# A decoder block on eight cores: attention items regrouped, halo tiles spread, convolution stores moved to another queue

## What was changed

Every unit becomes 8 items of two query blocks. The two heads of an item share one score tile of 128x1024 over two PSUM banks: one bias addition and one exponential an item. The score matmuls alternate between heads. There are 96 items in 48 groups; the sums of both items of the group before come in the middle of the projection steps. At the start of a head pair, the evacuation of the first sums comes one group later. Layer-norm tiles may fall on both items of a group. The 15 later halo tiles are spread over channel groups 2 to 7. SyncE issues the stores of the convolution.

```diff
 def unit_items(u):
+    nb = unit(u)[5]
+    return [divmod(2 * i, nb) for i in range(8)]
+
+def item_parts(u, idx):
     hp, g, s, dl, M, nb, KW = unit(u)
-    return [(c, [j for j in (j0, j0 + 1) if j <= nb]) for c in range(dl) for j0 in range(0, nb + 1, 2)]
+    c, b = unit_items(u)[idx]
+    if nb > 1:
+        return [(c, b, b, 0, 128), (c, b + 1, b, 128, 256), (c, b + 2, b + 1, 384, 128)]
+    return [(c + i, j, 0, 256 * i + 128 * j, 128) for i in range(2) for j in range(2)]
...
-NTMP, NP = 4, 8
+NTMP, NP = 2, 4
...
+        nstep = 4 * (KC - 2)
+        self.halo_step = {(2 + i * nstep // 15 // 4, i * nstep // 15 % 4): 17 + i for i in range(15)}
...
-        n = 17 + 4 * (c - 2) + tt
-        return n if c >= 2 and tt >= 0 and n < 32 else None
+        return self.halo_step.get((c, tt))
...
+        def store(m):
+            e.wait_ge(*tk.at("cv", m // 4, m % 4))
+            for k in range(2):
+                e.dma_start(out=self.s_d[CG * (2 * m + k):CG * (2 * m + k + 1)].rearrange("c f t -> f c t"),
...
         for c in range(2, KC):
             taps(c)
             spread(c)
+            for q in range(4):
+                store(4 * (c - 2) + q)
...
-        def store_and_add(c, q):
+        def add(c, q):
...
-                for k in range(2):
-                    e.dma_start(out=self.s_d[CG * (2 * m + k):CG * (2 * m + k + 1)].rearrange("c f t -> f c t"),
...
-        avail = [GROUPS[G][0] for G in range(5, 67) if G not in NORM_AT and G + 1 not in NORM_AT]
+        avail = [gi for G in range(3, 43) if G not in NORM_AT for gi in GROUPS[G]]
...
+        for c, j, b, col, n in item_parts(u, idx):
+            for h in range(2):
+                hs = slice(64 * h, 64 * h + 64)
+                ins = e.matmul(self.bank[2 + gi % 2 * 2 + h][:, col:col + n],
+                               self.kT[s][hs, c * KW + j * 128:c * KW + (j + 1) * 128],
+                               self.qT[s][hs, c * M + b * 128:c * M + b * 128 + n], start=True, stop=True)
+        ins.then_inc(*tk.inc("sc", gi))
...
     def p2_tensor(self, e):
...
-            for u, k in work[:-1]:
+            half = len(work) // 2
+            for u, k in work[:half]:
                 self.p2_proj(e, u, k)
-            for gi in before[:-1]:
+            for gi in before:
                 self.p2_pv(e, gi)
-            for u, k in work[-1:]:
+            for u, k in work[half:]:
                 self.p2_proj(e, u, k)
-            for gi in before[-1:]:
-                self.p2_pv(e, gi)
...
     def p2_scalar(self, e):
...
             self.p2_exp(e, group[0])
-            for u, k in work[:2]:
+            for u, k in work[:1]:
                 self.p2_evac_scalar(e, u, k)
             for gi in group[1:]:
                 self.p2_exp(e, gi)
-            for u, k in work[2:]:
+            for u, k in work[1:2]:
                 self.p2_evac_scalar(e, u, k)
...
-            if group[0] in self.ln_item:
-                self.ln_sigmoid(e, self.ln_item[group[0]])
+            for gi in group:
+                if gi in self.ln_item:
+                    self.ln_sigmoid(e, self.ln_item[gi])
+            for u, k in work[2:3]:
+                self.p2_evac_scalar(e, u, k)
             for hp, k in NORM_AT.get(G, ()):
-                if k < 6:
-                    self.norm_reciprocal(e, hp, k)
+                self.norm_reciprocal(e, hp, k)
+            for u, k in work[3:]:
+                self.p2_evac_scalar(e, u, k)
...
     def p2_vector(self, e):
...
+            e.scalar_tensor_tensor(out=self.tmp[gi % NTMP][:, :], in0=self.pst[1 + gi % 2][:, :], scalar=0.125,
+                                   in1=self.bias[u % 2][:, :, :].rearrange("p e n -> p (e n)"), op0=ALU.mult,
+                                   op1=ALU.add).then_inc(*tk.inc("stt", gi))
...
             for gi in GROUPS[G]:
                 stt(gi)
-            for u, k in work[:-1]:
+            half = len(work) // 2
+            for u, k in work[:half]:
                 self.p2_evac_vector(e, u, k)
+            for hp, k in NORM_AT.get(G - 1, ()):
+                self.norm_product(e, hp, k)
+            if G > 1 and opens_pair(G - 2):
+                for gi in GROUPS[G - 2]:
+                    evac_pv(gi)
...
+            if G > 0 and not opens_pair(G - 1):
+                for gi in GROUPS[G - 1]:
+                    evac_pv(gi)
+            for u, k in work[half:]:
+                self.p2_evac_vector(e, u, k)
```

More of the change, by code:

```diff
@@ L218 @@
     for k_ in range(8):
-        G_ = GROUP_OF[CLOSED_AT[(3 * hp_ + 2, k_ // 2 * 2 + 1)]] + 2
+        G_ = GROUP_OF[ITEM0[3 * hp_ + 2] + k_ // 2 * 2 + 1] + 2
         NORM_AT.setdefault(G_, []).append((hp_, k_))
@@ L451, in pA_sync @@
         e.dma_start(out=self.cmask[:, :], in_=self.cmask_d).then_inc(*tk.dma("cm", 0))
-        for n in range(6, 23):
+        for n in range(6, 22):
             self.pA_load(e, n)
@@ L458, in pA_sync @@
         spread(1)
+        def store(m):
+            e.wait_ge(*tk.at("cv", m // 4, m % 4))
+            for k in range(2):
+                e.dma_start(out=self.s_d[CG * (2 * m + k):CG * (2 * m + k + 1)].rearrange("c f t -> f c t"),
+                            in_=self.cst[m % 6][:, k * TP:(k + 1) * TP]
+                            ).then_inc(*tk.dma("sd", m % 6, m) if k else tk.dma("sd", m % 6, m, "first"))
         for c in range(2, KC):
@@ L464, in pA_sync @@
                             in_=self.bias_d[weight_row(0)]).then_inc(*tk.dma("bias", 0, 0))
+        for m in range(4 * (KC - 2), 4 * KC):
+            store(m)
         e.wait_ge(*tk.at("acc_sum"))
@@ L532, in pA_gpsimd @@
                 if c >= 3:
-                    store_and_add(c - 3, q)
+                    add(c - 3, q)
         for q in range(4):
-            store_and_add(KC - 1, q)
+            add(KC - 1, q)
     def pA_ht(self, n):
@@ L704, in pA_scalar @@
                 if n is not None:
-                    if n + 6 < 32:
-                        self.pA_load(e, n + 6)
+                    if n + 5 < 32:
+                        self.pA_load(e, n + 5)
                     square(n + 3)
@@ L861, in p2_tiles @@
         self.qT, self.kT, self.V = [[x, y] for x, y in zip(slot0, slot1)]
-        self.tmp = [A.alloc("tmp%d" % i, [128, 512], F32) for i in range(3)]
-        self.P = [A.alloc("P%d" % i, [128, 512], BF16) for i in range(6)]
+        self.tmp = [A.alloc("tmp%d" % i, [128, 1024], F32) for i in range(NTMP)]
+        self.P = [A.alloc("P%d" % i, [128, 2, 512], BF16) for i in range(2)]
         self.o_p4b = self.o_p4 + 32 * 1024
@@ L875, in p2_tiles @@
         self.lt2 = [over(nc, "lt2_0", [128, 512], F32, o_oT + 9216), A.alloc("lt2_1", [128, 512], F32)]
-        self.P += [A.alloc("P%d" % i, [128, 512], BF16) for i in range(6, NP)]
-        self.tmp += [A.alloc("tmp%d" % i, [128, 512], F32) for i in range(3, NTMP)]
+        self.P += [A.alloc("P%d" % i, [128, 2, 512], BF16) for i in range(2, NP)]
         self.sT = over(nc, "sT", [128, KC, T], BF16, self.o_wq + 2048)
@@ L981, in p2_sync @@
             if 2 <= u + 1 < NU:
-                e.wait_ge(*tk.at("stt", ITEM0[u] - 1, 1))
+                e.wait_ge(*tk.at("stt", ITEM0[u] - 1))
                 e.dma_start(out=self.bias[(u + 1) % 2][:, :, :].rearrange("p a b -> p (a b)"),
@@ L1008, in p2_sync @@
                     if k == 1:
-                        e.wait_ge(*tk.at("sc", ITEM0[NU - 1] - 1, 1))
+                        e.wait_ge(*tk.at("sc", ITEM0[NU - 1] - 1))
                     if k == 2:
@@ L1100, in p2_scores @@
         hp, g, s, dl, M, nb, KW = unit(u)
-        c, jl = unit_items(u)[idx]
         gi = ITEM0[u] + idx
@@ L1107, in p2_scores @@
             e.wait_ge(*tk.at(*evac_key(n - 3)))
[L1108 to L1121, removed]
+        if gi >= 2:
+            e.wait_ge(*tk.at("stt", gi - 2))
+        else:
+            e.wait_ge(*tk.at("u", KC - 1, -1))
+            e.wait_ge(*tk.at("cv", KC - 1, 3))
+        for c, j, b, col, n in item_parts(u, idx):
[5 more added lines that the diff above has]
+        ins.then_inc(*tk.inc("sc", gi))
     def p2_pv(self, e, gi):
@@ L1135, in p2_pv @@
             e.wait_ge(*tk.at(*evac_key(n - 3)))
[L1136 to L1155, removed]
-    def p2_wait_pv(self, e, gi):
[L1159 to L1165, removed]
+        e.wait_ge(*tk.at("exp", gi))
+        if gi >= 2:
+            e.wait_ge(*tk.at("acc", gi - 2))
+        parts = sorted(item_parts(u, idx), key=lambda part: -part[4])
+        for h in range(2):
+            for i, (c, j, b, col, n) in enumerate(parts):
+                at = h * 256 + (col // 256 * 128 if n == 128 else 0)
+                ins = e.matmul(self.bank[6 + gi % 2][:, at:at + n],
+                               self.V[s][:, c * (nb + 1) + j, h:h + 2, :].rearrange("p e d -> p (e d)"),
+                               self.P[gi % NP][:, h, col:col + n], start=(h == 0 and i == 0),
+                               stop=(h == 1 and i == len(parts) - 1))
+        ins.then_inc(*tk.inc("pv", gi))
```

(126 more changed lines are left out.)

8 lines of the change are left out of this document (1 added, 7 removed).

## The computation

```python
h = rms_norm(x, g_pre_mix)
q, k, v, glu_in, z_ga, z_gc = split(h @ w_in)
# three head groups of 8 heads, (window, dilation) = (128,1), (512,4), (2048,16):
# per residue class, 128-query blocks attend the previous and the current 128-key block
s = q @ k * 64**-0.5 + bias;  s = where(valid, s, -1e30)
lse = logsumexp(s);  o_g = exp(s - lse) @ v
o = sum_g softmax_over_groups(lse)[g] * o_g;  y_attn = o @ w_attn_out
u = (a + b) * sigmoid(gate);  u = depthwise_causal_conv(u, 31 taps) + b_dw
y_conv = silu(layer_norm(u)) @ w_conv_out + b_conv_out
x = x + rms_norm((sigmoid(z_ga) * y_attn + sigmoid(z_gc) * y_conv) @ w_mix_out)
x = x + rms_norm(swiglu(rms_norm(x)))
```

## Where the time went without the edit

| what | before |
|---|---|
| median of 3 runs | 1397.24 us (1396.83 to 1429.89) |
| profiled execution, its own time | 1394.07 us |
| span of its slowest core | 1392.5 us |
| PE / DVE / ACT / POOL busy | 1318.5 / 685.4 / 559.6 / 406.5 us |
| PE busy in 70 to 140 us | 57.33 of 70 us, granted clock 0.93 |
| PE busy in 140 to 210 us | 65.85 of 70 us, granted clock 1.00 |
| PE waits in 94 to 215 us | 9.7 (load of u), 2.4, 2.0, 1.6, 0.8 us |
| one score addition, 128x512 | 687 ns |
| one exponential, 128x512 | 624 ns |
| normalising product; copy into acc | 736 ns; 1049 ns |
| the three steps of one layer-norm sigmoid | 621, 726, 633 ns |

### Profiler output for the unedited kernel

One profiled execution on the slowest core, in us unless ns is written; L12 is line 12 of the kernel. 1 busy time (PEld: TensorE's weight loads), 2 busy tenths in 40 slices (PEclk: granted clock), 3 DMA queues, 4 the chain that ended last, 5 costly groups with the idle time before them and its releaser, 6 DMA issues.

```text
span 1392.5 us, 26410 instructions; the slowest of 8 cores (1385.0 to 1392.5 us)
## 1 busy us (share of the span) xinstructions
PE 1318.5 (95%) x9152; PEld 722.0 (52%) x9152; DVE 685.4 (49%) x972; ACT 559.6 (40%) x1087; POOL 406.5 (29%) x491
## 2 busy tenths in 40 slices
PE   3879999999899899989899999999999999999997
PEld 2445556666666666757444444544444444444443
DVE  4769983365566566467744444952222333111223
ACT  4635433376577577576721221731111332111111
POOL 3729994164155136042000000721100111000000
PEclk9989999999999999999999999999999999999999
DMA  9575542323224204174561112618844113444011
GB/s 243 181 188 158 135 136 55 79 67 81 47 52 121 51 23 113 40 129 108 150 136 21 26 16 68 205 32 152 154 76 86 48 46 72 77 77 78 16 61 61
DMA packets 59936, 127.52 MB, mean 92 GB/s; under 512 B 7184, under 2 KB 33824, under 8 KB 59680
## 3 DMA queue, kind: packets, MB, share of 16 engines
q0 software_dynamic: 24416, 56.14, 23.6%
q1 hardware_dynamic: 34096, 64.98, 14.1%
q10 hardware_dynamic: 1296, 4.72, 1.2%
HBM read 155.06 MB, written 22.63 MB: 128 GB/s over the span
## 4 chain that ended last, share of the span: by engine, by line
PE 82%; issue 4%; DVE 3%; ACT 3%; POOL 3%; DMA 3%; SPq 1%; DVEq 0%; ACTq 0%; POOLq 0%
PE ps L343 63%; PE ps L1756 8%; PE ps L1444 4%; PE ps L1146 2%; PE ps L1118 2%; DMA xin<-x_own 2%; POOL usum L505 1%; ACT lnd L1264 1%; DMA u<-u_d 1%; PE ps L1745 1%; DVE xsp L762 1%; SPq L442 1%; PE ps L1640 1%; DVE tmp L1336 1%; POOL stat L481 1%
## 5 line engine op out<-in xcount | busy, mean ns | idle before, releaser
L343 PE MATMUL ps<-h2T,wf 128*128 128x512 bf16 x1408 | 304.2, 379 | 0.0
L343 PEld LDWEIGHTS ps<-h2T,wf 128*128 128x128 bf16 x1408 | 137.8, 98 | 166.1
L343 PE MATMUL ps<-hT_own,wq 128*128 128x512 bf16 x768 | 184.9, 389 | 4.1 <-ACT qT L1206 3.3
L1806 DVE TENSOR_TENSOR aT<-sgf,ps 128x512 bf16<-128x512 f32 x88 | 60.5, 688 | 237.1 <-PE ps L343 237.1
L1773 ACT ACTIVATE sgf<-ps 128x512 f32<-128x512 f32 x88 | 52.7, 599 | 244.9 <-PE ps L343 244.9
L1756 PE MATMUL ps<-wf,aT 128*128 128x512 bf16 x660 | 144.1, 379 | 0.0
L1336 DVE SCALAR_TENSOR_TENSOR tmp<-ps,bias 128x256 f32<-128x256 f32 (+3 forms) x296 | 128.1, 496 | 6.8 <-PE ps L1118 5.1
L343 PE MATMUL ps<-hT_own,wglu 128*128 128x512 bf16 (+1 forms) x640 | 120.1, 342 | 6.9 <-DVE uT L782 4.4
L1226 ACT ACTIVATE P<-tmp 128x256 bf16<-128x256 f32 (+2 forms) x256 | 106.5, 466 | 43.8 <-DVE tmp L1336 43.6
L343 PEld LDWEIGHTS ps<-hT_own,wq 128*128 128x128 bf16 x768 | 71.7, 99 | 87.3 <-issue 17.6
L343 PE MATMUL ps<-hT_own,hT_halo 128*128 128x512 bf16 x512 | 116.4, 379 | 0.0
(11 more groups left out here) (150 smaller groups left out, 1823.5 us busy)
## 6 DMA issues: line engine op xcount, KB each, us to landing
wf<-w_f POOLq DMA_DIRECT2D x55, 512.0 KB, 6.5
wq<-w_qkv POOLq DMA_DIRECT2D x12, 768.0 KB, 8.4
xin<-x_own SPq DMA_DIRECT2D x16, 512.0 KB, 10.8
x<-x_own SPq DMA_DIRECT2D x16, 512.0 KB, 17.4
y<-x SPq DMA_DIRECT2D x15, 512.0 KB, 2.6
bias<-bias SPq DMA_DIRECT2D x12, 512.0 KB, 6.5
xin<-x_halo ACTq DMA_DIRECT2D x9, 512.0 KB, 5.7
u_d<-uT SPq DMA_DIRECT2D x8, 520.0 KB, 4.7
```

The lines of the kernel that those rows point to most:

```text
L343: ins = e.matmul(out, l, r, start=(start and i == 0), stop=(stop and i == len(pairs) - 1))
L1806: e.tensor_tensor(out=self.aT[:, j, qq * 512:(qq + 1) * 512], in0=self.sgf[n % 2][:, :], in1=self.bank[self.p6_pair(n) + 1][:, :], op=ALU. ...
```

## A guess before measuring

The prediction took TensorE, busy 95% of the span, to bound the kernel. Its terms summed as 6 (first stage) + 6 (heads) + 3 (switching) - 2 (ScalarE) = 13 us, giving 1384 us, range 1368 to 1400 us.

## Measured

Change in run time: -1.3%.

The changed kernel takes 1377.51 us (median of 4 runs, 1376.42 to 1380.35) against 1397.03 us before, measured beside it. The ratio is 0.9865, with a 95% interval of 0.9846 to 0.9885: 1.35% faster, 19.5 us. In some executions of any of these kernels the cores of one die show a lower granted clock and take longer; the ratios here leave those executions out.

What follows compares the result with a forecast made beforehand.

Steps and rivals of the forecast that it cites:

- The scores and the alternation of the heads: Attention stage: eight score matmuls took 0.33 us; alternating the two heads, which use different rows, may save 6 us.
- The switching of work: Attention stage: 48 groups instead of 76 save 3 us of switching on TensorE.
- The wait at a new head pair: Attention stage: TensorE's 11.4 us of waits for score banks move to a pair's first sums, about as long; 0 us gained.
- ScalarE's sigmoids and doubled exponentials: Attention stage: some groups hold two 1.98 us sigmoids ahead of an evacuation, on top of exponentials over 1 us; 2 us lost.
- the way to a slower time: ScalarE's work holds back both projection banks in most of 48 groups, 0.5 us or more each: about 1410 us; chance 0.04.
- The first stage: Convolution stage: stores on SyncE and thinner halo tiles give back 6 us of TensorE's waits behind GpSimd.
- The wait for the load of u: Convolution stage: TensorE's one wait of 9.7 us, for the first phase-major load, stays.
- The other waits: Convolution stage: TensorE's waits up to 215 us, 6.8 us in all, behind GpSimd's 30.9 us of store issues; 6 us back.

## Afterwards

### Why the prediction was right, and where it was not

The forecast was 1384 us, 13 us faster, in a range of 1368 to 1400 us; measured were 1377.5 us, 19.5 us faster. The range held, but partly by luck: one term of the sum was worth nothing, a forecast loss did not come, and two terms were too small.

The main cause of the gain is the attention stage. It went from 424.3 us to 406.8 us as a mean of eight cores, and with the change of that stage alone the kernel went from 1394.9 to 1382.0 us. The forecast gave that stage 7 us. Its 17.5 us are, as far as they are known, fewer changes between matmuls of 64 rows and of 128 rows (6 us), shorter waits of TensorE (4 us) and less time at a low clock (4 to 5 us). The first of these is shown by runs of its own; the other two are read from the traces of before and after. Against the forecast's terms:

- **The scores and the alternation of the heads** (forecast: 6 us from the heads on different rows). This step failed. With the heads one after the other again, the kernel took 1376.5 us, as fast as with them in alternation, and the scores took 26.8 us against 26.4. The forecast had taken 0.33 us for 1024 columns as poor overlap of the two heads. In truth 2048 columns took 0.55 us, so 0.22 us of the 0.33 were columns and 0.11 us the entry into the block.
- **The switching of work** (forecast: 3 us for 28 fewer groups). The mechanism was right and the size too small. A block of scores costs 0.11 us to enter, and the work ahead of it ends about 0.10 us later than ahead of 128-row work. With the scores split into twice as many blocks, the scores and the projection steps took 10.6 us more for 48 blocks, and the kernel 1392.0 us. At 0.21 to 0.22 us, 28 fewer blocks are worth 6 us. With the sums split in the same way, nothing changed (1377.3 us). So what costs is the change between 64-row and 128-row matmuls, not a change of operands or of purpose. The Trainium skill, page "TensorEngine Tiling (Array Packing)", section "Key Properties", says that a change of tiling mode drains TensorE; by that rule, the trace agrees, with the 0.21 to 0.22 us above. The same section says that different tiles can run in parallel; the trace agrees: 2048 columns of scores took 0.55 us, where 2048 columns of sums on all rows took 0.88 us, and the order of the heads didn't matter.
- **The wait at a new head pair** (forecast: the same wait in a new place, 0 us). The place was right: TensorE waited 3.37 us for VectorE's copy of the accumulator at the sums, where it had waited 3.47 us for the bias addition at the scores. The term was mis-sized. All waits of the stage fell from 17.8 to 13.7 us: those at the scores and sums from 13.4 to 10.6 us, those for the projection banks from 4.3 to 3.1 us. On the slowest cores there is also one stretch less at a low clock. Before, four blocks of scores that followed a wait took 1.2 to 1.3 us instead of 0.33, and the steps behind them 3.0 to 3.4 us instead of 1.73. After, three openings had such a stretch, with the steps at 2.7 to 3.05 us, while the first wait, 1.97 us long, was followed by a step at full speed. I work that out as 4 to 5 us: 4 times 2.4 us less 3 times 1.5 to 1.8 us. No run changes the clock or these waits alone.
- **ScalarE's sigmoids and doubled exponentials** (forecast: 2 us lost; as the way to a slower time, 0.5 us in most groups). This did not happen: from 345 to 700 us TensorE waited 1.1 us in all for ScalarE after the change, and 3.5 us before.

The switching, the waits and the clock make 14 to 15 of the 17.5 us. No run assigns the last 3 us or so to a cause.

The first stage was forecast at 6 us: with the stores on SyncE and the halo tiles spread thinner, TensorE's waits behind GpSimd, 6.8 us, were to go, and a wait of 9.7 us for the first load of u was to stay. The changed kernel is 4.5 us faster than with the attention stage's change alone (the two intervals overlap), so the size was near, but by luck: neither step held on the slowest core.

- **The wait for the load of u did not stay.** On the slowest core it was 0.2 us after the change, on the others 1.4 to 3.3 us. With the stores back on GpSimd and only the halo tiles spread, it was 1.5 to 4.5 us; with the first stage as before, up to 10.1 us. Why the load comes sooner is not shown.
- **The other waits did not go.** GpSimd did lose its 30.9 us of issues, but SyncE then needed 5.1 to 7.3 us for eight stores, behind the spreading of u of a later channel group. ScalarE waited 11 to 18 us for stores to land on four cores, and TensorE's waits there, 6.5 to 7.9 us a core before, were 8.2 to 9.9 us; on the other four they were 2.6 to 4.4 us. The four that waited reached the attention stage at 257 to 260 us, the others at 247 to 251 us. The slowest core sets the time, so the gain of the fast four is not seen: with the stores issued by GpSimd again and the halo tiles spread, the kernel took 1377.3 us, the same as with the whole change.

So the slowest core reached the attention stage at 259.9 us, where it had been 259.6 us before. What the profiles of the full change and of the attention stage's change alone differ by is mostly a wait of 2.0 us for a weight near the end of the attention stage, and 1.7 us of slower matmuls behind it, which the slowest core of the full change does not have.

The Trainium skill, page "DMA: Bandwidth & Descriptors", section "Issuing engines are not separate DMA queues", says that spreading DMAs over engines saves only the sequencer's time to start them, usually small beside the transfer. The trace agrees for a single store of 64 KB, which took about 0.6 us to issue and had landed 2.1 to 8.6 us later; but eight in a row held the engine that issued them for 5.1 to 7.3 us.

### What to carry to other kernels

Where matmuls of 64 rows alternate with matmuls of 128 rows, count the changes and gather the 64-row work in fewer, larger blocks; the order inside a block is free, and so is the order among 128-row work. Before you call a fixed cost "bad overlap", compare two block sizes in the trace: the part that does not grow with the columns is the entry. When a stream of small transfers moves to another engine, look at what that engine already waits for and issues ahead of them, and judge by the slowest core and not by the mean.

### What the runs showed of the hardware

- Two 64-row matmuls on different halves of the array overlapped whether the heads were issued in alternation or one after the other: 0.55 and 0.56 us for the same block. With three matmuls of one head ahead of three of the other in the program, the other head's first one still started 10 ns after the first of all, and 57 ns ahead of the second matmul of the leading head (on core 3, at 521.1 us).
- After most waits of 3.4 us and more the granted clock fell, and the work behind it ran at about half speed for the next 3 to 4 us. The windows of core 7 after the change (busy us and instructions of each engine, granted clock, DMA share, GB/s) show the stretch behind the wait of 1.97 us and the one behind the wait of 3.37 us:

```profile
266.00:272.00 6.00, 5.92 (x42) 2.82 (x43) 3.28 (x4) 5.38 (x8) 0.00 (x0) 1.00 0.05 10
384.00:390.00 6.00, 5.75 (x51) 3.70 (x49) 2.52 (x3) 1.17 (x3) 0.00 (x0) 0.72 0.00 0
```

  The first stretch is wholly at 2.4 GHz. In the second the clock is 0.72 on average, a part of it at 1.2 GHz, and the projection step in it took 3.04 us from start to start instead of 1.73 us. The length of the wait did not decide it alone: before the change a wait of 1.25 us was followed by a stretch at a mean clock of 0.72, and on core 0 after the change one wait of 3.37 us was followed by a stretch wholly at 2.4 GHz (the windows of core 3 before and of core 0 after):

```profile
263.00:269.00 6.00, 5.72 (x25) 2.59 (x26) 3.47 (x9) 4.56 (x10) 0.00 (x0) 0.72 0.53 109
483.00:489.00 6.00, 5.74 (x85) 4.48 (x83) 3.47 (x5) 2.48 (x4) 0.10 (x1) 1.00 0.01 3
```

- Eight cores that run the same program split into two sets, about 9 us apart, once SyncE issued the stores. In all four executions one core of each pair (0 and 1, 2 and 3, 4 and 5, 6 and 7) finished 5.7 to 10.5 us behind the other; with only the stores put back on GpSimd the two of a pair were 0.5 to 5.3 us apart. In the trace of the changed kernel one and the same store was issued 3.6 us later on core 1 than on core 0, and the work that waited for it began 8.6 instead of 2.1 us after the issue. What ties the two cores of a pair is not shown.
